# Two attention blocks: strands 1 and 2 exchange their lags, and the output map begins beside the end of strand 0

**Profiler page.** How to read it: one execution, slowest core, us unless ns; L and a number is a source line. 1 busy time by engine, 2 the same in 40 slices (tenths; PEclk the granted TensorE clock), 3 DMA queues, 4 the chain that set the end, 5 groups by cost and what they waited for, 6 DMA issues and landing times.

```text
span 2930.6 us, 45217 instructions
## 1 busy us (share of the span) xinstructions
PE 2792.4 (95%) x20028; PEld 2306.4 (79%) x20028; DVE 1444.6 (49%) x2266; ACT 988.2 (34%) x1490; POOL 170.1 (6%) x166
## 2 busy tenths in 40 slices
PE   8999999999989999999999799999999897999998
PEld 7877888878778888887768778888887587788887
DVE  4575443344575434433454574443634645743436
ACT  4343422233344223323352234232333522332422
POOL 0200000001100000000013300000000033000000
PEclk9989999999989999999989899999999898999999
DMA  5102222223003222221000033222220001132221
GB/s 195 46 1 97 87 99 95 94 73 114 16 1 129 100 101 96 92 92 58 15 1 12 38 128 115 87 101 94 77 80 29 1 3 46 73 127 103 87 101 58
DMA packets 31011, 216.83 MB, mean 74 GB/s; under 512 B 3680, under 2 KB 3936, under 8 KB 6368
## 3 DMA queue, kind: packets, MB, share of 16 engines
q1 hardware_dynamic: 30816, 213.94, 20.2%
HBM read 211.83 MB, written 2.10 MB: 73 GB/s over the span
## 4 chain that ended last, share of the span: by engine, by line
PE 88%; DVE 8%; ACT 2%; issue 1%; PEld 0%; PEldq 0%; ACTq 0%; DMA 0%; SPq 0%; DVEq 0%
PE PS L570 81%; PE PS L573 3%; PE PS L771 2%; DVE SC L1381 1%; DVE X L1389 1%; DVE SM L1392 1%; DVE R L1381 1%; DVE SM L1381 1%; PE PS L855 1%; PE PS L1185 1%; PE PS L1135 1%; DVE LN L1381 0%; ACT LN L2171 0%; PE PS L764 0%; PEld PS L570 0%
## 5 line engine op out<-in xcount | busy, mean ns | idle before, releaser
L570 PE MATMUL PS<-H,SPL 128*128 128x512 f32 (+1 forms) x4560 | 1054.3, 391 | 5.0 <-DVE H L1389 3.6
L570 PEld LDWEIGHTS PS<-H,SPL 128*128 128x128 f32 (+1 forms) x4560 | 851.5, 188 | 188.1 <-issue 6.5
L1381 DVE TENSOR_TENSOR SPL<-RAW,SPL 128x2048 fp32r<-128x2048 f32 (+3 forms) x192 | 429.6, 2239 | 679.0 <-ACT SPL L2171 675.9
L2171 ACT ACTIVATE SPL<-RAW 128x2048 fp32r<-128x2048 f32 (+3 forms) x192 | 358.1, 1869 | 782.1 <-PE PS L570 755.1
L570 PE MATMUL PS<-SPL,Uu 128*128 128x512 f32 x2592 | 589.8, 389 | 0.0
L570 PEld LDWEIGHTS PS<-SPL,Uu 128*128 128x128 f32 x2592 | 486.5, 188 | 101.0
L570 PE MATMUL PS<-SPL,H 128*128 128x512 f32 (+2 forms) x2016 | 431.2, 374 | 2.3 <-DVE SPL L1381 1.6
L570 PEld LDWEIGHTS PS<-SPL,H 128*128 128x128 f32 x2016 | 362.9, 189 | 69.0 <-DVE SPL L1381 2.1
L2171 ACT ACTIVATE R<-PS 128x512 f32<-128x512 f32 (+1 forms) x154 | 88.4, 584 | 187.0 <-PE PS L570 156.7
L1381 DVE TENSOR_TENSOR R<-R,PS 128x512 f32<-128x512 f32 (+1 forms) x98 | 64.7, 661 | 106.3 <-PE PS L570 90.8
L2171 ACT ACTIVATE Uu<-R 128x512 fp32r<-128x512 f32 x108 | 68.3, 632 | 142.2 <-DVE R L1381 142.2
(11 more groups left out here) (239 smaller groups left out, 2492.6 us busy)
## 6 DMA issues: line engine op xcount, KB each, us to landing
RAW<-in_wA SPq DMA_DIRECT2D x84, 1024.0 KB, 4.8
RAW<-in_wB SPq DMA_DIRECT2D x84, 1024.0 KB, 4.8
RAW<-in_wAo SPq DMA_DIRECT2D x8, 1024.0 KB, 4.8
RAW<-in_wBo SPq DMA_DIRECT2D x8, 1024.0 KB, 4.9
LN<-in_ln SPq DMA_DIRECT2D x4, 1024.0 KB, 6.5
P<-in_pB SPq DMA_DIRECT2D x2, 1920.0 KB, 9.0
RAW<-in_wBm SPq DMA_DIRECT2D x4, 704.0 KB, 4.0
X<-in_x SPq DMA_DIRECT2D x4, 512.0 KB, 5.2
```

Of the source, the lines that this page charges most:

```text
L570: return pe.matmul(out, l_, r_, start=start, stop=stop)
L1381: return v.tensor_tensor(out, a, b, o)
L2171: return a.activation(out, in_, f, scale=scale)
```

**Old kernel.**

| what | value |
|---|---|
| median of 3 runs (lowest to highest) | 2932.13 us (2926.76 to 2936.65) |
| profiled execution, its own time | 2932.62 us |
| its span | 2930.6 us |
| mean granted TensorE clock | 0.965 |
| TensorE matmuls busy | 2792.4 us (95%) |
| VectorE busy | 1444.6 us (49%) |
| ScalarE busy | 988.2 us (34%) |
| share of the chain that ended last: TensorE, VectorE, ScalarE | 88%, 8%, 2% |

**Computes.**

```python
def _layer(x, norm1, w_in, ..., w_out, norm2, w_ff1, w_ff2):
    z = _rms(x, norm1) @ w_in
    (aq, ak, av, bq, bk, bv, bf, cq, ck, cv, ci, cf, co) = _split_in_proj(z)
    ya = _swa_attention(rope(rms(aq)), rope(rms(ak)), av, swa_sinks)   # 8 heads, window 128
    yb = _fox_attention(rms(bq), rms(bk), bv, log_sigmoid(bf + bias))  # 4 heads, causal, decayed
    hc = _rms(_mlstm(cq, ck, cv, ci + bias, cf + bias), mlstm_out_norm)  # 4 heads, chunks of 64
    yc = sigmoid(co) * hc
    x = x + jnp.concatenate([ya, yb, yc], axis=-1) @ w_out
    u = _rms(x, norm2) @ w_ff1
    return x + jnp.square(jax.nn.relu(u)) @ w_ff2
```

**Patch.** The lags become 0, 4 and 2 turns for strands 0, 1 and 2, so strand 2 ends before strand 1. A new generator `early` stands last in the turns of TensorE, VectorE and ScalarE. When strands 1 and 2 are done, TensorE transposes the first four chunks of Y into banks 4, 5, 2 and 3, which these strands have left, and multiplies tiles 2 and 3, then, when strand 0 is done, tiles 0 and 1, all ahead of the fence. VectorE makes the low part of the first weight group as soon as strand 2 has ended and the low parts of Y after strand 1. `out_tile` waits once for all four low parts instead of for each. `FB` moves from the storage of that weight group to `LN`.

```diff
--- before.py
+++ after.py
@@ -391,7 +391,7 @@
                           ("tmh1", 8), ("rsh1", 8)):
             sm_at[name_] = SM[:, sm_next:sm_next + w_]
             sm_next += w_
-        FB = SC[:, 6144:8192].rearrange("p (h k) -> p h k", h=4)
+        FB = LN[:, 0:2048].rearrange("p (h k) -> p h k", h=4)
         VW = SC[:, 8192:9232].rearrange("p (a k) -> p a k", a=16)
         ST = SC[:, 9232:10272].rearrange("p (i a k) -> p i a k", i=8, a=2)
         S8f = SC[:, 10272:11296]
@@ -452,6 +452,8 @@
         ua += [fox(n, m) for n in (1, 0) for m in range(2)]
         UNITS_A = [ua[i::3] for i in range(3)]
         AT_S = [0, 2048, 4096]
+        LAGS = (0, 4, 2)
+        early_banks = (4, 5, 2, 3)
 
         def buf_a(i):
             return (SC[:, AT_S[i]:AT_S[i] + 1024], SC[:, AT_S[i] + 1024:AT_S[i] + 2048],
@@ -676,20 +678,21 @@
                         ins = tr(bank(b)[:, t * 128:(t + 1) * 128], src(c, t))
                     ins.then_inc(s.ht, 1)
 
-            def out_tile(b):
+            def out_tile(b, order=(0, 1, 2, 3)):
 
                 i = at["group"]
                 hi, lo = slot(i)
-                if b == 0:
+                if b == order[0]:
                     pe.wait_ge(s.lo, i + 1)
+                    pe.wait_ge(s.hl, at["h2"] + 4)
                 sl = slice(b * 128, (b + 1) * 128)
                 for k in range(4):
-                    ah, al = from_h2(k) if b == 0 else h2(k)
+                    ah, al = h2(k)
                     wh, wl = hi[:, k * 512:(k + 1) * 512], lo[:, k * 512:(k + 1) * 512]
                     mm(bank(sets[0][b]), ah[:, sl], wh, k == 0, False)
                     mm(bank(sets[0][b]), ah[:, sl], wl, False, False)
                     ins = mm(bank(sets[0][b]), al[:, sl], wh, False, False)
-                if b == 3:
+                if b == order[3]:
                     assert done_mm(ins) == used_at[i]
                     at["group"] += 1
 
@@ -945,7 +948,24 @@
                 pe.wait_ge(s.qv, n["qv"])
                 free.clear()
                 flags.clear()
-                turns(head(l), *[strand(i, UNITS_A[i], lag=2 * i) for i in range(3)])
+                turns(head(l), *[strand(i, UNITS_A[i], lag=LAGS[i]) for i in range(3)], early())
+
+            def early():
+
+                while not flags.keys() >= {("at", 1), ("at", 2)}:
+                    yield
+                for i in (1, 2):
+                    pe.wait_ge(s.at_y[i], n["at", i])
+                at["h2"] = n("h2", 8) - 8
+                turned_y(lambda c, t: YA[:, t, c * 128:(c + 1) * 128], range(4), early_banks)
+                yield
+                for b in (2, 3, 0, 1):
+                    while b == 0 and ("at", 0) not in flags:
+                        yield
+                    if b == 0:
+                        pe.wait_ge(s.at_y[0], n["at", 0])
+                    out_tile(b, (2, 3, 0, 1))
+                    yield
 
             def stick():
                 for h in range(4):
@@ -1308,12 +1328,7 @@
                     pe.wait_ge(s.cst, 32)
                 mixer_a(l)
                 fence()
-                at["h2"] = n("h2", 8) - 8
-                turned_y(lambda c, t: YA[:, t, c * 128:(c + 1) * 128], range(4), sets[1])
-                out_tile(0)
                 turned_y(lambda c, t: YA[:, t, c * 128:(c + 1) * 128], range(4, 8), sets[1])
-                for b in range(1, 4):
-                    out_tile(b)
                 out_rest((l, "out"))
                 chunk((l, "out", 1), 2, of_h2, "T", sets[1], freed=by_add)
                 transposed(plain_x, added)
@@ -1804,7 +1819,16 @@
                         sc = 0.125 if c in (0, 1, 2, 3, 5, 6, 11, 12) else 1.0
                         ts(QT[:, c, :], bank(idx % 8), sc, None, ALU.mult, None).then_inc(s.qv, 1)
                 flags.clear()
-                turns(head(l), *[strand(i, UNITS_A[i], lag=2 * i) for i in range(3)])
+                turns(head(l), *[strand(i, UNITS_A[i], lag=LAGS[i]) for i in range(3)], early(l))
+
+            def early(l):
+                while ("at", 2) not in flags:
+                    yield
+                low_part(first_group(l) + 11)
+                while ("at", 1) not in flags:
+                    yield
+                yield
+                low_y(range(4), early_banks)
 
             def latent_norm(l):
                 ss, rs, tmp = (SM[:, 1312 + 8 * i:1320 + 8 * i] for i in range(3))
@@ -2081,8 +2105,6 @@
                 fence()
                 mixer_a(l)
                 fence()
-                low_part(first_group(l) + 11)
-                low_y(range(4), sets[1])
                 low_part(first_group(l) + 12)
                 low_y(range(4, 8), sets[1])
                 left = dense((l, "out"), norm="rms")
@@ -2214,6 +2236,11 @@
                 a.wait_ge(s.at_y[2], len(UNITS_A[2]) * (l + 1))
                 high_part(first_group(l) + 11)
 
+            def early():
+                while not flags.keys() >= {("at", 1), ("at", 2)}:
+                    yield
+                high_y(range(4), early_banks)
+
             def first_split_b(l):
                 while not flags.keys() >= {("post", 0), ("post", 1)}:
                     yield
@@ -2438,7 +2465,7 @@
                         sc = 0.125 if c in (0, 1, 2, 3, 5, 6, 11, 12) else 1.0
                         act(QT[:, c, :], bank(idx % 8), ACT.Copy, scale=sc).then_inc(s.qa, 1)
                 flags.clear()
-                turns(head(l), *[strand(i, UNITS_A[i], lag=2 * i) for i in range(3)], first_split(l))
+                turns(head(l), *[strand(i, UNITS_A[i], lag=LAGS[i]) for i in range(3)], first_split(l), early())
 
             def latent_norm(l):
                 ss, rs, tmp = (SM[:, 1312 + 8 * i:1320 + 8 * i] for i in range(3))
@@ -2649,7 +2676,6 @@
                 fence()
                 mixer_a(l)
                 fence()
-                high_y(range(4), sets[1])
                 high_part(first_group(l) + 12)
                 high_y(range(4, 8), sets[1])
                 left = dense("rms")
```

**Effect.** Slower: a run takes 0.99% more time than it did.

| kernel | median us | ratio to the kernel before, 95% interval |
|---|---|---|
| before | 2931.18 (4 runs) | 1 |
| changed | 2961.55 (2960.06 to 2962.88, 4 runs) | 1.0099 [1.0083, 1.0115] |

So the change costs 30.4 us. The profiled execution took 2962.21 us with a span of 2960.2 us; TensorE's busy time rose by 5 us only, from 2792.4 to 2797.7 us.

What follows compares the result with a forecast made beforehand. It took TensorE's waits at each attention's end and the second weight split, open behind the fence, as the bound: 7.0 us per block, 14 in two, 2946, less a little for a faster clock: 2945 us, range 2933 to 2953.

Steps and rivals of the forecast that it cites:

- The 4.35 us gap at the attention's end isn't filled.: Attention's end: TensorE still waits 4.35 us for the third strand's exponentials, since the early transposes follow its last ones in program order.
- The weight split slips ahead of the mLSTM's last reduction in both queues, 4.2 us.: ScalarE converts (1.90 us), VectorE subtracts (2.29 us), then reduces; the third strand's transposes move from 242.3 to about 246.5.
- From those transposes to the second half of the map 21.7 us, of them 4.8 for a split that was covered before; 18.9 us before.: Transposes, 48 matmuls (10.9), fence (0.7), then the second weight group's split in the open (4.8); second half begins at 268.2.
- 7 us per block, 14 in all.: Each attention block: the output map's second half begins at 268.2 instead of 261.2, 7.0 us later, 14 in two blocks.
- The two stretches that the prediction priced: Up to the third strand's transposes (242.3 to about 246.5), and from there to the output map's second half (261.2 to 268.2).
- It ends faster if the new order lets the split run in idle time of both engines.: Before the mLSTM's last reduction: only the early start counts, about 3 us per block, 2926 us; faster had chance 0.11.

**Why the prediction had the direction right and the size wrong.**

The main cause of the loss: the 48 matmuls of the output map's first half were the cover under which ScalarE and VectorE split the weights of the second half. Ahead of the fence, where all engines meet when the attention is done, they fill no gap of TensorE, since the other two idle meanwhile (12.09 and 13.18 us in the first block), and behind the fence the split lies open, with a wait of 3.06 us. With the strands' old order and these 48 matmuls early, the kernel took 1.0098 of the time before; with the matmuls alone put back behind the fence, and the transposes still early, 1.0024. In the profiled executions the two attention blocks were 20.0 and 8.8 us longer than before; the rest of the difference between these two ratios lies outside them, and no wait accounts for it. Where the matmuls stay ahead of the fence and the second split goes there too, it is 1.0040 in the old order and 1.0070 in the new one. The new order of strands is the second cause: by itself it cost 0.52% [0.36, 0.69].

Point by point:

- *The 4.35 us gap at the attention's end isn't filled.* Right. The early transposes stand in TensorE's queue behind the last ones of the strand that ends last (strand 0; the prediction calls it the third), so the gap was 7.50 us with the change, and still 4.35 us with the strands' order put back.
- *The weight split slips ahead of the mLSTM's last reduction in both queues, 4.2 us.* Right: from the mLSTM's last products to those transposes it took 4.0 us more in each block (6.83 to 10.85 and 10.86 us). With three quarters of that split taken away, 2.9 of them went. The Trainium skill, page "TensorE: Matmul & The Clock Gate", section "Architectural detail: the array is 16× 32×32, not 1× 128×128", says that ScalarE's and VectorE's queues are strictly first in, first out. The trace agrees: the reduction began at 246.58 us, as the subtraction ended (244.38 + 2.29), though its input had been there since 242.5.
- *From those transposes to the second half of the map 21.7 us, of them 4.8 for a split that was covered before; 18.9 us before.* Right: 21.88 us in both blocks, against 18.85 and 19.89.
- *7 us per block, 14 in all.* Wrong: 10.2 and 16.7 us in the profiled executions, 30 us by the medians (2931.2 to 2961.6). The two stretches that the prediction priced gave 13.0 of these 26.9 us, close to its 14, and by the mechanism that it named. The step that failed is the end of the sum: it stopped where the second half of the map begins and took everything else as unchanged. Three terms were set to zero that are not:
  - *The order of the strands.* It was looked at only for what it does to the weight split. The stretch from the attention's first transposes to the mLSTM's last products grew by 1.7 and 7.8 us with the change, and by the same with the order alone. The order alone cost 17 us by the medians (2926.7 to 2944.1), 11.5 us in the profiled blocks; TensorE's waits in the first attention rose from 14.9 to 18.2 us, 3.6 of them for VectorE's copies of transposed probabilities, for which it had not waited before.
  - *The clock behind an added wait.* The second half's 144 matmuls were taken as unchanged. They took 34.19 and 35.61 us against 32.77 and 32.72, at granted clocks of 0.95 and 0.91 against 1.00. In all six profiled blocks in which the wait of 3.06 us stands ahead of them the clock was 0.91 to 0.96; in the four in which the second split had gone ahead of the fence, and the wait was 0.32 to 0.68 us, it was 1.00, and the matmuls took 32.7 us in the first block of both kernels.
  - *The other two blocks.* They were taken as untouched. But the function that multiplies a tile of the map's first half serves them too, and with the change it waits once for all four low parts: TensorE's wait there went from 2.5 to 4.3 us in each, 3.6 us in the two. With the order alone, which leaves that function as it was, it stayed at 2.48 us.
- *It ends faster if the new order lets the split run in idle time of both engines.* It did not: VectorE was idle for 2.23 us ahead of the subtraction, but held in its queue the reduction that the strand's end was waiting for.

What stays open: the parts don't add up. Order alone 0.52%, early start alone 0.98%, both together 0.99%. Part of that is shown: with the new order the split delays the attention's end by 4.0 us, with the old one it delays the low parts of Y, and the early matmuls waited 2.92 us. The rest isn't: with the early start in the old order 10.8 us of the profiled loss lie behind the two blocks, of which the other blocks' waits are 3.6; its profiled execution, the longest of four, has 9.5 us more in the last block's mixers and output map, 8.4 of them in TensorE's busy time, at a granted clock of 0.92 against 0.94. Why the clock fell there was not followed further. Some parts of the change were not tried by themselves: the 48 matmuls were not put back behind the fence in the new order, and the one wait for four low parts was not taken back alone, so that it makes the longer waits of the other two blocks is read from the diff and from which kernels have them. Nor was the move of the buffer `FB`; with the old order and only the transposes early, a kernel that has this move, the first attention took 105.9 us up to the mLSTM's last products, against 105.7 before.

**What to carry to other kernels.**

Before work is moved ahead of a barrier, see what the other engines do beside it where it stands now: here a block of matmuls was the cover of the next conversion, and had to take that along. In queues filled in program order, a piece that may start when two of three strands are done starts only when its own engine has passed everything filled in before it; read the place in the queue, not the time at which the data are ready. A sum of waits is too small if it stops at the moved code: add what the clock takes behind each new wait, try a reordering alone, and look up every other place that uses a function which was changed for this one.

**What was not expected of the hardware.**

TensorE's clock differs between like instructions with like work before them. In the second block's attention 32 small matmuls, 11 us behind the fence, took 3.90 us in the kernel before and 6.75 us in the changed one (the columns of stretches as above, the granted clock third from the end):

```profile
778.87:782.77 3.90, 3.89 (x32) 3.70 (x32) 1.07 (x1) 1.79 (x3) 0.00 (x0) 1.00 0.02 4
```

```profile
789.85:796.60 6.75, 6.75 (x32) 6.56 (x32) 1.08 (x1) 1.79 (x3) 0.00 (x0) 0.54 0.01 2
```

A granted clock of 1.00 in the first, which is the upper level (2.4 GHz), and of 0.54 in the second, nearly all at the lower (1.2 GHz); ahead of both TensorE had done the same transposes and matmuls since the fence and waited 0.27 us. The stretch from the first transposes to the mLSTM's first products with its states took between 44.2 us (granted clock 0.92) and 48.9 us (0.85) in the sixteen attention blocks of the eight profiles: 44.2 to 46.1 us with the strands' old order, 44.5 to 48.9 us with the new one. So a single profile may carry some 4 us of this per block. The Trainium skill, page "TensorE: Matmul & The Clock Gate", section "What's actually happening" of its part 1, says that the point where the clock changes varies from run to run of one kernel; these profiles agree as far as code that is the same goes, but show one execution of each kernel only.
